# A decoder layer on eight cores: GLA first, the norm inside its halo units, weights converted on the way in

**Profiler page.** One profiled execution on the slowest core, in us unless ns is written; L12 is line 12 of the kernel. 1 busy time (PEld: TensorE's weight loads), 2 busy tenths in 40 slices (PEclk: granted clock), 3 DMA queues, 4 the chain that ended last, 5 costly groups with the idle time before them and its releaser, 6 DMA issues.

```text
span 1347.7 us, 25607 instructions; the slowest of 8 cores (1336.3 to 1347.7 us)
## 1 busy us (share of the span) xinstructions
PE 1199.1 (89%) x7492; PEld 619.5 (46%) x7492; DVE 739.8 (55%) x1532; ACT 684.1 (51%) x1481; POOL 18.7 (1%) x43
## 2 busy tenths in 40 slices
...
GB/s 185 257 253 172 87 88 14 13 14 76 89 67 17 53 111 51 41 25 51 140 61 16 17 25 25 56 81 30 1 55 120 170 172 164 48 78 126 47 125 126
DMA packets 75574, 112.76 MB, mean 84 GB/s; under 512 B 7696, under 2 KB 44816, under 8 KB 75440
## 3 DMA queue, kind: packets, MB, share of 16 engines
...
q0 software_dynamic: 3584, 12.58, 2.4%
...
## 4 chain that ended last, share of the span: by engine, by line
PE 69%; DVE 10%; ACT 8%; issue 8%; DMA 4%; DVEq 1%; ACTq 1%; SPq 1%; POOL 0%; POOLq 0%
PE bank L568 19%; PE bank L941 8%; PE bank L914 6%; PE bank L937 6%; PE bank L983 4%; DMA xt<-xs 4%; PE bank L729 3%; PE bank L715 2%; PE bank L767 2%; PE bank L616 2%; PE bank L789 2%; PE bank L955 2%; PE bank L583 2%; PE bank L609 1%; PE bank L610 1%
## 5 line engine op out<-in xcount | busy, mean ns | idle before, releaser
L568 PE MATMUL bank<-wbuf,hTo 128*128 128x512 bf16 x1152 | 266.6, 380 | 3.5 <-DVE kqn L1429 3.4
L568 PEld LDWEIGHTS bank<-wbuf,hTo 128*128 128x128 bf16 x1152 | 128.7, 119 | 100.2 <-issue 7.9
L1110 ACT ACTIVATE PT<-bank 128x512 bf16<-128x512 f32 x192 | 104.2, 596 | 38.9 <-PE bank L618 38.8
L941 PE MATMUL bank<-hTo,wfc 128*128 128x512 bf16 x512 | 122.5, 383 | 0.0
L1415 DVE TENSOR_REDUCE ssq<-sqs 128x8 f32<-128x512 f32 x117 | 79.8, 682 | 71.0 <-ACT sqs L1099 62.5
L553 PE MATMUL bank<-cbf,xn 128*128 128x128 bf16 x256 | 32.4, 307 | 92.2 <-DVE xn L1376 92.2
L1276 ACT ACTIVATE sg<-bank 128x512 f32<-128x512 f32 x64 | 38.2, 597 | 120.4 <-PE bank L941 119.8
L914 PE MATMUL bank<-hTo,hTh 128*128 128x512 bf16 x384 | 85.8, 387 | 1.1 <-DVE ubT L1616 1.1
L568 PE MATMUL bank<-wbuf,hTh 128*128 128x512 bf16 x336 | 82.5, 391 | 1.2 <-DVE hTo L1395 1.2
L941 PEld LDWEIGHTS bank<-hTo,wfc 128*128 128x128 bf16 x512 | 50.5, 99 | 61.5 <-issue 1.9
L1428 DVE TENSOR_TENSOR tr<-bank,rs 128x128 f32<-128x128 f32 x117 | 34.1, 292 | 72.3 <-ACT rs L1054 65.6
...
## 6 DMA issues: line engine op xcount, KB each, us to landing
...
```

The costliest lines, as they stand in the source:

```text
L568: mm = pe.matmul(m.banks[tile % 3], lhsT=m.hsrc(b.L0, 128, b.d, c), rhs=W[:, c, :], start=(c == 0), stop=(c == 7))
L941: mm = pe.matmul(B[2 * p + 1], lhsT=wt[:, goff + c, :], rhs=m.hTo[:, c, tok], start=(c == 0), stop=(c == 7))
L1110: act.activation(out=m.PT[e % 4], in_=m.banks[4 + which], func=AF.Exp, scale=0.125).then_inc(s["ex"], 1)
```

**Old kernel.**

| | us |
|---|---|
| median of 3 runs (1350.64 to 1351.72) | 1350.68 |
| the profiled execution | 1349.31 |
| span of its slowest core (core 1; the eight: 1336.3 to 1347.7) | 1347.7 |
| busy in the span: PE, DVE, ACT, Pool | 1199.1, 739.8, 684.1, 18.7 |
| PE's share of the chain that ended last | 69% |
| DVE's, ACT's and DMA's share of that chain | 10%, 8%, 4% |

**Task.**

```
h  = RMSNorm(x) * g
qA,kA,vA,zA, qB,kB,vB,aB,zB, gA,gB = split(h @ W_in)
yA = (attention(qA,kA,vA) * silu(zA)) @ W_projA        # 3 head groups, window 128 steps, dilation 1, 4, 16
yB = (GLA(qB,kB,vB,aB) * silu(zB)) @ W_projB           # gated linear attention, 4 heads of 128 keys, 256 values
x  = x + (sigmoid(gA)*yA + sigmoid(gB)*yB) @ W_out
x  = x + (p @ W_ple) * sigmoid(RMSNorm(x) * g_ple @ W_ple_gate)
```

**Change tried.** GLA becomes the first stage, and the norm is done inside it. Four tiles are normalised ahead of unit 0, then two in each of the units 0 to 13 (unit_tiles), halo tiles first in the order in which the units need them, then the own ones. The ring of x has four tiles. ACT computes the inverse root (Square, Ln, Exp; no reciprocal on DVE), DVE multiplies by it and by the norm's weight, which lies in a row ngb on all partitions (one SCALAR_TENSOR_TENSOR in place of a TENSOR_SCALAR), and DVE copies all 32 transposed tiles. The normalised halo tiles stay on chip (xg); their 16 stores and 16 loads are gone.

With the norm's weight in the rows, no weight is multiplied any more: all weights come by DMAs from the Pool queue, which read f32 and write bf16. The 80 casts of DVE and the 72 + 38 of ACT are gone, and SP's staging loads. Each such DMA takes 512 KB to 1 MB of f32; a block of the merge comes in four (pieces with rows of 128 columns), the first three blocks at the end of attention, block fc from 3 on when block fc-3 is done.

GLA's output has no room during attention: Pool stores its 16 tiles in DRAM (scru), SP loads them during attention's last group. Angles, sines and tables move from the start to the own chunks 12, 13 and 14. The last output transposes move into attention's iteration 0, and the first three z products into attention's last three iterations. In the final norm the weight comes from a row too (pngb, one more load of 512 KB ahead of SP's loads of x).

```diff
+def unit_tiles(u):
+    return range(4 + 2 * u, min(6 + 2 * u, 32))
...
+    def x_load(t):
+        j = X_ORDER[t]
+        if t >= 4:
+            sp.wait_ge(s["xn"], t - 3)
+        sp.dma_start(out=m.xt[t % 4], in_=m.xs[j * 128:(j + 1) * 128, :]).then_inc(s["x_in%d" % (t % 4)], 16)
+
+    x_load(0)
+    sp.dma_start(out=m.cbf, in_=m.cbf_d).then_inc(s["const_a"], 16)
+    sp.dma_start(out=m.ngb, in_=m.ng_d).then_inc(s["const_a"], 16)
+    x_load(1)
+    x_load(2)
+    x_load(3)
+    sp.dma_start(out=m.w2aug, in_=m.w2_d).then_inc(s["const_b"], 16)
+    x_load(4)
+    x_load(5)
+    for dst, src in ((m.trif, m.trif_d), (m.gqb, m.gq_d), (m.gkb, m.gk_d), (m.gqk, m.gqk_d),
+                     (m.gnb, m.gn_d)):
+        sp.dma_start(out=dst, in_=src).then_inc(s["const_b"], 16)
+    for u in range(13):
+        for t in unit_tiles(u + 1):
+            x_load(t)
...
+        if a is not None and a.d == 1 and not a.halo:
+            if a.J == 0:
+                sp.wait_ge(s["k_mm"], last.n + 1)
+                sp.wait_ge(s["v_mm"], last.n + 1)
+                sp.wait_ge(s["u_st0"], 128)
+                sp.wait_ge(s["u_st1"], 128)
+            sp.dma_start(out=m.ubT[:, a.J].rearrange("p c t -> p (c t)"),
+                         in_=m.scru[a.J * 128:(a.J + 1) * 128, :]).then_inc(s["u_in"], 16)
...
             pv(c, 1, 1)
         if a is not None and not a.halo:
             project(a, a.qt, 0, "q_mm")
+        if NB <= i < NB + 3:
+            if i == NB:
+                pe.wait_ge(s["w2_in2"], 96)
+                pe.wait_ge(s["k_free"], NB)
+                pe.wait_ge(s["v_free"], NB)
+                pe.wait_ge(s["q_free"], 48)
+            z_product(nc, m, s, i - NB)
...
+    def x_transposes(t):
+        pe.wait_ge(s["xn"], t + 1)
+        if t >= 2:
+            pe.wait_ge(s["hT"], t - 1)
+        pv = m.bankb[6 + t % 2].rearrange("p (c t) -> p c t", t=128)
+        for c in range(8):
+            x = pe.transpose(out=pv[:, c, :], in_=m.xn_of(t)[:, c * 128:(c + 1) * 128], identity=m.ident)
+        x.then_inc(s["x_tr"], 1)
...
     for u in range(16):
-        if u < 15 or u == 15:
-            logits(u + 1)
+        logits(u + 1)
         if u % 4 == 2:
             if u >= 6:
                 pe.wait_ge(s["glr"], u // 4 + 1)
@@ -858,6 +785,8 @@
         k_proj(u)
         if u >= 1:
             k_transposes(u - 1)
+        for t in unit_tiles(u):
+            x_transposes(t)
...
+def z_product(nc, m, s, k):
+    tg, which, fc = Z_TILES[k]
+    W = m.Wzg if which == "g" else m.Wza
+    for c in range(8):
+        mm = pe.matmul(m.banks[k % 8], lhsT=W[:, c, fc * 128:(fc + 1) * 128],
+                       rhs=m.hTo[:, c, tg * 512:(tg + 1) * 512], start=(c == 0), stop=(c == 7))
+    mm.then_inc(s["z_ps"], 1)
...
+    def stats(t):
+        col = m.ss1[:, t:t + 1]
+        act.wait_ge(s["x_in%d" % (t % 4)], 16 * (t // 4 + 1))
+        if t >= 1:
+            act.wait_ge(s["x_sq"], t)
+        act.activation(out=m.junk, in_=m.xt[t % 4], func=AF.Square, accum_out=col).then_inc(s["x_sq"], 1)
+        act.wait_ge(s["x_sq"], t + 1)
+        act.activation(out=col, in_=col, func=AF.Ln, scale=1.0 / D, bias=EPS).then_inc(s["x_ln"], 1)
+        act.wait_ge(s["x_ln"], t + 1)
+        act.activation(out=col, in_=col, func=AF.Exp, scale=-0.5).then_inc(s["x_rs"], 1)
...
     for u in range(16):
         gate(u + 1)
         if u % 4 == 2:
             gate_rows(u // 4 + 1, m.banks[4])
         decays(u)
+        for t in unit_tiles(u + 1):
+            stats(t)
...
         norms(j)
+        if j == 13:
+            sines()
...
-    def casts(ks):
-        for k in ks:
-            step = MERGE_STEPS[k]
-            if merge_on_dve(step):
-                continue
-            act.wait_ge(s["m_in%d" % (k % 4)], 16 * (k // 4 + 1))
-            st = m.stg4[k % 4]
-            if step[0] == "fc":
-                nch, off, _ = FC_PART[step[2]]
-                fc = step[1]
-                if fc >= 3:
-                    act.wait_ge(s["y_ps"], 8 * (fc - 2))
-                act.activation(out=m.wfc[fc % 3][:, off:off + nch, :], in_=st[:, 0:nch, :], func=AF.Copy).then_inc(
-                    s["m_casta"], 1)
-                continue
...
-    def wv_cast(k):
-        c, half = k // 2, k % 2
-        v.wait_ge(s["wv_in%d" % (k % 2)], 16 * (k // 2 + 1))
-        v.tensor_scalar(out=m.Wvg[:, c, half * 512:(half + 1) * 512], in0=m.stg3[k % 2], scalar1=m.ngT[:, c:c + 1],
-                        scalar2=None, op0=ALU.mult).then_inc(s["wv_cast"], 1)
-
-    def z_cast(k):
-        which, c, h = Z_STEPS[k]
-        dst = m.Wzg[:, c, h * 512:(h + 1) * 512] if which == "g" else m.Wza[:, c, :]
-        v.wait_ge(s["z_in%d" % (k % 2)], 16 * (k // 2 + 1))
-        v.tensor_scalar(out=dst, in0=m.stgz[k % 2], scalar1=m.ngT[:, c:c + 1], scalar2=None, op0=ALU.mult).then_inc(
-            s["z_cast"], 1)
+    def normalise(t):
+        v.wait_ge(s["x_rs"], t + 1)
+        if t >= 20:
+            v.wait_ge(s["x_tr"], t - 3)
+        v.scalar_tensor_tensor(out=m.xn_of(t), in0=m.xt[t % 4], scalar=m.ss1[:, t:t + 1], in1=m.ngb, op0=ALU.mult,
+                               op1=ALU.mult).then_inc(s["xn"], 1)
+
+    def rows(t):
+        v.wait_ge(s["x_tr"], t + 1)
+        v.tensor_copy(out=m.hT_of(t), in_=m.bankb[6 + t % 2].rearrange("p (c t) -> p c t", t=128)).then_inc(s["hT"], 1)
...
     for u in range(16):
         sums(u + 1)
         keys(u)
         if u >= 1:
             key_rows(u - 1)
-        wv_cast(u)
+        for t in unit_tiles(u):
+            rows(t)
+        for t in unit_tiles(u + 1):
+            normalise(t)
...
-        for _ in range(1 if j < 8 else 2):
-            z_cast(zk)
-            zk += 1
+        if j == 12:
+            dve_positions(nc, m, s)
+            dve_angles(nc, m, s, 0)
+        if j == 13:
+            dve_angles(nc, m, s, 1)
+        if j == 14:
+            dve_tables(nc, m, s)
     out_norm(15)
     out_rows(14)
-    out_rows(15)
...
-        v.tensor_scalar(out=m.xn5[J % 2], in0=m.x1[J], scalar1=col, scalar2=None, op0=ALU.mult).then_inc(s["xm"], 1)
+        v.scalar_tensor_tensor(out=m.xn5[J % 2], in0=m.x1[J], scalar=col, in1=m.pngb, op0=ALU.mult, op1=ALU.mult).then_inc(
+            s["xm"], 1)
...
+def pool_gla(nc, m, s):
+    pool.dma_start(out=m.Wgl, in_=columns(m, 0, 8, C_GLR, 16)).then_inc(s["wgl_in"], 16)
+    for k in range(4):
+        pool.dma_start(out=m.Wkg[:, 2 * k:2 * k + 2, :], in_=columns(m, 2 * k, 2 * k + 2, C_KG, 512)).then_inc(s["wk_in"], 16)
+    for k in range(2):
+        pool.wait_ge(s["k_ps"], 2 * k + 1)
+        pool.dma_start(out=m.Wqg[:, 4 * k:4 * k + 4, :], in_=columns(m, 4 * k, 4 * k + 4, C_QG, 512)).then_inc(s["wq_in"], 16)
+    for k in range(4):
+        pool.wait_ge(s["k_ps"], 2 * k + 5)
+        c, col = 4 * (k % 2), 512 * (k // 2)
+        pool.dma_start(out=m.Wvg[:, c:c + 4, col:col + 512], in_=columns(m, c, c + 4, C_VG + col, 512)).then_inc(s["wv_in"], 16)
+    pool.wait_ge(s["gt_ps"], 8)
...
+        if j < 6:
+            pool.wait_ge(s["v_ps"], 2 * j + 2)
+            o, col = ((512, C_KA + 1024), (1024, C_VA + 1024), (0, C_QA + 1024))[j // 2]
+            c = 4 * (j % 2)
+            pool.dma_start(out=m.wbuf[0][:, c:c + 4, o:o + 512], in_=columns(m, c, c + 4, col, 512)).then_inc(s["w1_in"], 16)
+        pool.wait_ge(s["ubT"], j + 1)
+        pool.dma_start(out=m.scru[j * 128:(j + 1) * 128, :],
+                       in_=m.ubst[j % 2].rearrange("p c t -> p (c t)")).then_inc(s["u_st%d" % (j % 2)], 16)
...
+        for p in range(6):
+            pool.wait_ge(s["k_mm"], first.n + 2 * p + 1)
+            o, col = group_columns(g)[p // 2]
+            c = 4 * (p % 2)
+            pool.dma_start(out=m.wbuf[(g + 1) % 2][:, c:c + 4, o:o + 512], in_=columns(m, c, c + 4, col, 512)).then_inc(
+                s["w2_in%d" % g], 16)
...
+    pool.wait_ge(s["k_mm"], NB)
+    pool.wait_ge(s["v_mm"], NB)
+    pool.wait_ge(s["q_mm"], 48)
+    for fc in range(8):
+        if fc >= 3:
+            pool.wait_ge(s["y_ps"], 8 * (fc - 2))
+        for (nch, off), src in zip(FC_PART, srcs):
+            pool.dma_start(out=m.wfc[fc % 3][:, off:off + nch, :],
+                           in_=src[:, fc * 128:(fc + 1) * 128].rearrange("(c p) n -> p c n", p=128)).then_inc(
+                s["m_in%d" % (fc % 3)], 16)
+        if fc == 2:
+            pool.wait_ge(s["ua"], 16)
+            pool.wait_ge(s["uab"], 32)
+            pool.wait_ge(s["z_ps"], 40)
+        if fc >= 2:
+            for dst, src in bigs[2 * fc - 4:2 * fc - 2]:
+                pool.dma_start(out=dst, in_=src.rearrange("(c p) n -> p c n", p=128)).then_inc(s["big_in"], 16)
+    for c in range(2):
+        pool.dma_start(out=m.pTb[c], in_=m.pT_d[c * 128:(c + 1) * 128, :]).then_inc(s["big_in"], 16)
```

More of the change, by code:

```diff
@@ new lines, in sbuf_gla @@
+    def sbuf_gla(self, tables, base):
+        first = self.wbuf[0].rearrange("p c n -> p (c n)")
+        second = self.wbuf[1].rearrange("p c n -> p (c n)")
```

(18 more changed lines are left out.)

660 lines of the change are left out of this document (242 added, 418 removed), and 3 rows, old and new, of the table SIGNALS.

**Predicted.** The norm was taken as bound by 28 MB of transfers, attention, z and merge by PE's products. Norm and halo units falling from 198.7 to 137 us gave nearly the whole gain; stages summed to 1284.3 span, 1287 us forecast, range 1268 to 1322.

**Outcome.** Faster: a run takes 4.9% less time than it did.

The changed kernel takes 1283.5 us (median of 4 runs, 1283.3 to 1285.0) against 1350.7 beside it: ratio 0.951, 95% interval 0.949 to 0.953. The forecast was 1287, the range 1268 to 1322. The profiled execution took 1283.52 us, its slowest core (core 7) spans 1281.9. Times given for the experiments are medians of the executions in which no die ran at a lower clock than the other.

The account below looks back on a forecast made before the run.

Parts of the forecast that it names:

- Units: GLA's halo units with the norm inside: DVE leads at 6.3 us a unit at PE's high clock, 7.0 expected.
- start: Before unit 0: 5.1 MB at 224 GB/s takes 23 us, then an uncovered chain of 10; unit 0 starts at 33.
- The mixed pace: Halo units: a quarter at PE's low clock, 0.75 x 6.3 + 0.25 x 9.2 = 7.0 us a unit.
- The low clock: Rival: PE stays at 1.2 GHz through the halo units, 9.2 us each, 29 us more, 1316; chance 0.16.
- Transfers: Rival in the halo units: x's tile pairs share the engines with weight chunks, 8 us a unit, 1300; chance 0.12.
- The overlap: Laying the norm over the halo units; the rival without it had 10 us a unit, 1326, chance 0.04.
- Starving: Rival in the merge: slow converting transfers keep PE waiting for weights, 1393 at four times the plain price; chance 0.07.
- Final: Final stage: longer DVE normalisations, 16 x 0.5 us, hide beside PE's products except the last; plus 0.5, bounds 0.5 and 2.
- Attention: Attention, 471.6 us: removing ACT's 72 casts, covered by PE's own work, saves 1 us, bounds 0 to 4.
- tail and z: Attention's tail and z: three z products of 1.8 us fill 5.4 us of the tail's idle time; 101.0 instead of 105.8.
- Own chunks: GLA's own chunks and last transposes: tables and sines add 9 us (bounds 0 and 15), moved transposes 3; together 175.3.
- the prediction's sign for this stage: GLA's own chunks 12 to 14 would be 2 to 4 us longer than the others.

Follow-up runs that it names:

- both experiments on it: Against the changed kernel: next tile's residual added before this tile's final normalisation, 1271.5 us; multiplication by the final norm's weight left out, 1274.7 us.
- the experiment: Kernel before the change with 48 of attention's 72 weight casts cut to 16 of 512 columns: 1344.4 us, ratio 0.996.

**Why the prediction held, and where it did not.**

- **Units: right, by the mechanism named; start: right by luck.** The units took 6.57 us (7.0), with DVE's work the bound. Unit 0's keys came at 33.8 us (33), but both terms of that sum were off. The fourth tile of x was in by 18.0 us, not by 23, and PE never waited for the key weights. The chain behind it took 15.8 us, not 10: the Square and root of the tile (1.8) were not counted, normalisation to gate rows took 4.0 for 2.6, gate rows to logits 5.1 for 4.2, and the two logits with an Exp between them 4.9, where 3.2 with Exp and Ln had been counted (2.04 each at PE's low clock, 1.12 in later units). The mixed pace was off in its form: PE's clock fell again in several units (eight key products in 3.59 at 66.0 and at 119.2), not in the first ones only, as the prediction had put it. With DVE at 6.1 a unit most of that is hidden. PE's granted clock was 0.92 over the stage.
- **The rivals.** The low clock did come, but without 9.2 us a unit on the mean. Transfers delayed a normalisation now and then (the 1.72 and 0.85 above), but a pair of tiles behind a chunk of another queue did not cost 8 us. The overlap is real (26 us). Starving did not come: by the records the converting packets took 1.253 x 24 x 16 / 10310 = 47 ns each against 49 for plain ones, which carry 24.12 MB / 28167 = 856 bytes on the mean. By the Trainium skill (DMA: Bandwidth & Descriptors, Specifications) transfers under 512 bytes are read, modified and written, and the prediction took from that a price at least doubled. The measurement does not show it here, for rows of 256 bytes written on chip from 512 read.
- **HBM's rate.** By windows the first 14 us moved 220 GB/s and the next 20 174. The Trainium skill (HBM Reference, Specifications (TRN2)) has some 358 GB/s for a core while both cores of a pair stream; neither window comes near it. Unit 0's time, close as it is to the one worked out from 224, does not decide between the two, as the last transfer that it waited for was x's at 18.0 us, but for the constants of the first logits.
- **Final: wrong.** The step "16 x 0.5 beside PE's products, and only the last is in the open" failed. It took the longer normalisation to fit into idle time of DVE. That idle time, 1.69 us ahead of each reciprocal, is a wait for ACT's result on the tile in hand, in a loop that DVE closes itself, and that loop took 3.98 us where PE needed 3.90: there was no room at all. Each longer normalisation went into the pace, 16 x 0.53 = 8.5, and both experiments on it agree. The row ahead of x cost some 1.5 more, within the 2 us that the step allowed for it, and the first products behind the loop 1.3: together the 11.3 us by which the stage grew.
- **Attention: right in kind, too small; tail and z: close, by two errors.** The step took 1 us for the 72 casts, out of bounds of 0 to 4; the experiment gives 5.1 for two thirds of them. Attention itself, between the same two products, fell from 471.6 to 465.2, so the prediction's own test, a change of more than 4 us, speaks against this step. The tail and z came to 99.0 for 101.0, by two errors of opposite sign. The three z products did not vanish in the tail's idle time: the tail grew from 19.8 to 21.1, so they filled some 4 us of it, not 5.4. And z's products, counted at 86.0/48, became shorter: before, z ran at a mean granted clock of 0.97, now, behind attention, at 1.00: 77.9/45 = 1.73 us a product instead of 1.79.
- **Own chunks: nearly right (172.4 for 175.3).** By PE's output products (L833 before, L756 now) the last three steps from chunk to chunk take 9.9, 9.1 and 9.5 us, before 8.0, 7.4 and 7.5: 5.6 in sum, where 9 had been counted. They are longer than their own of before by 2 us, but not longer than the other chunks, which take 10.4 to 12.2 in both kernels; the prediction's sign for this stage was put wrongly. And in the last step the price is not DVE's tables alone: without them it takes 8.8, without ACT's sines as well 7.6.
